# Windowed attention: the mask added by a bf16 product, softmax read from PSUM, gate products ahead of scores

## The chip, the cores and the metric

The kernel runs on one core of one Trainium2 chip. TensorE (PE in the rows; its weight loads are PEld) multiplies matrices into PSUM, VectorE (DVE) and ScalarE (ACT) read PSUM and SBUF, GpSimd (POOL) and SyncE (SP) here mostly prepare constants and start transfers. The metric is device time in microseconds (us), the median of a few executions; one further execution was profiled, and all rows come from it.

## The reference

Two layers of a hybrid block run over 128 context tokens and 256 latent tokens. Each layer has a mixer (grouped-query attention and a convolution branch, merged by sigmoid gates) and a mixture of experts. The change touches the attention alone:

```python
mask = (jnp.abs(qpos[:, None] - kpos[None, :]) <= WINDOW) & (kpos >= 0)[None, :] & (kpos < L)[None, :]
s_loc = jnp.einsum('bqhgd,bkhd->bhgqk', qi, kb).astype(jnp.float32) * scale
s_loc = jnp.where(mask, s_loc, NEG)
s_ctx = jnp.einsum('bqhgd,bchd->bhgqc', qi, kc).astype(jnp.float32) * scale
p = sink_softmax(jnp.concatenate([s_loc, s_ctx], axis=-1), sink).astype(v.dtype)
```

There are 8 heads of 64 features, a window of 128 tokens, NEG = -1e30 and scale = 1/8. A block is 128 query tokens. Context tokens (one block) see each other without a mask. Each of the two latent blocks sees 256 latent keys and 128 cached keys; of these 384 columns only one 128x128 square holds masked places, a triangle in the key block that is not the query's own.

## The kernel before

Everything is placed by hand: each engine has one written order, and semaphores connect them. A layer's attention is cut into 12 units: unit i has query block i // 4 (0 to 3 context, 4 to 11 latent) and heads 2(i % 4) and 2(i % 4) + 1. For every unit TensorE runs:

- `scores(i)` (L1006): one fp32 product for each head. A head has 64 features, so head e = 0 stands on partitions 0 to 63 and e = 1 on 64 to 127; their results go to PSUM banks 0 and 1. An fp32 product shows in the trace as two passes, so a unit has four records.
- `turn_probs(i)` (L1016): transposes of the probabilities, and `pv(i)` (L1031): the product with the values.

Between these stand "fillers", work of the same layer that attention doesn't need: 16 gate products (`wide_split`, L959 to L961, 24 matmuls of 384 columns each) and 8 pieces of the conditioning product (L780, "ada"). The order in unit i is scores(i+1), filler 2i, turn_probs(i), filler 2i+1, pv(i). Filler 12 begins with `mod_cols` (L792), which needs a row that ScalarE copies out (L1529, tile mixtmp).

VectorE runs `soft_a(i)`: scale the scores out of PSUM to the SBUF tile probs (L2120 in context units; L2122, with the mask added, in latent units), signal the two banks free, take the row maximum (L2127) and two small operations (L2128, L2129). ScalarE then runs `exponentials(i)` (L1510, L1512), and VectorE `soft_b(i)`: the sum, the reciprocal (L2135, L2136) and the scaling of probs (L2138), for which turn_probs(i) waits. VectorE's order in unit i is soft_b(i), soft_a(i+1), `lower_gate` in 7 of the 12 units (L2104, the low part of a weight chunk for the next gate product, after ScalarE's high part, L1480), and the unit's share of the convolution's taps (L2088, 9 or 10 of them).

Weights come through a ring of 6 slots of 1 MB. The load of gate chunk g+2 waits until both products of chunk g have read their slot.

Of the kernel before, what the change touches and what calls it, by code (L numbers as in the profile page):

```python
# [24 lines left out]
ALU = mybir.AluOpType  # L25
# [150 lines left out]
def build(nc, A):  # L176
    START, USES, MOE_AT = bank_table()
    ctx = ExitStack()
    with ctx:
# [117 lines left out]
        sel = sb("sel", [P, 8])  # L297
        mask = sb("mask", [P, 2, 3 * P])
        rope = sb("rope", [P, 2, 2, HD])
# [66 lines left out]
        consts_v = sem("consts_v")  # L366
        consts2 = sem("consts2")
        chain_p = sem("chain_p")
        x_in = [sem(f"x_in{t}") for t in range(NT)]
# [375 lines left out]
        def _(pe):  # L745
# [136 lines left out]
            for l in range(DEPTH):  # L882
# [113 lines left out]
                def scores(i):  # L996
                    bk, p = units[i]
                    if i == 0:
                        for st_, q in (("qT", 0), ("qT", 1), ("qT", 2), ("kT", 0), ("kT", 1)):
                            b, n = use(st_, q, l)  # L1000
                            pe.wait_ge(freed[b], n + 1)
                    k0, nk = (0, P) if bk == 0 else (P, 3 * P)
                    for e in range(2):
                        b, n = use("scores", 2 * i + e, l)
                        begin(b, n)
                        pe.matmul(ps[:, b, 0:nk], qT[64 * e:64 * e + 64, p, bk * P:(bk + 1) * P],  # L1006
                                  kT[64 * e:64 * e + 64, p // 2, k0:k0 + nk], start=True, stop=True).then_inc(full[b], 1)

# [29 lines left out]
                scores(0)  # L1038
                for i in range(UNITS):
                    if i + 1 < UNITS:  # L1040
                        scores(i + 1)
                    filler(2 * i)
                    turn_probs(i)
                    filler(2 * i + 1)
                    pv(i)
# [298 lines left out]
        def _(act):  # L1344
# [82 lines left out]
            for l in range(DEPTH):  # L1427
# [78 lines left out]
                def exponentials(i):  # L1506
                    nk = P if i < 4 else 3 * P
                    act.wait_ge(sm_max, l * UNITS + (i + 1))
                    for e in range(2):
                        act.activation(probs[:, i % 2, e, 0:nk], probs[:, i % 2, e, 0:nk], ACT.Exp,  # L1510
                                       bias=st[:, i % 2, e:e + 1], accum_out=st[:, i % 2, 4 + e:5 + e])
                    act.activation(st[:, i % 2, 2:4], st[:, i % 2, 2:4], ACT.Exp).then_inc(sm_exp, 1)  # L1512
# [240 lines left out]
        def _(pool):  # L1753
# [11 lines left out]

            pool.affine_select(out=mask[:, 0, 0:TL], in_=mask[:, 0, 0:TL], compare_op=ALU.is_ge, fill=NEG, base=P,
                               pattern=[[-1, TL]], channel_multiplier=1).then_inc(consts2, 1)
            pool.affine_select(out=mask[:, 1, 0:TL], in_=mask[:, 1, 0:TL], compare_op=ALU.is_ge, fill=NEG, base=0,
                               pattern=[[1, TL]], channel_multiplier=-1).then_inc(consts2, 1)

# [88 lines left out]
        def _(dve):  # L1859
# [19 lines left out]
            dve.tensor_copy(ones_b[:], ones[:])  # L1879
            dve.tensor_copy(before_b[:], before[:])  # L1880
            dve.wait_ge(consts2, 6)
            assert steps[0] == BASE
            steps[0] = 0
# [90 lines left out]
            for l in range(DEPTH):  # L1974
# [132 lines left out]
                def soft_a(i):  # L2107
# [3 lines left out]
                    for b, n in bs:  # L2111
                        dve.wait_ge(full[b], n + 1)
                    if i >= 2:
                        for e in range(2):
                            tb, tn = use("probsT", 2 * (i - 2) + e, l)
                            dve.wait_ge(full[tb], tn + 1)
                    b0 = bs[0][0]
                    pr_ = probs[:, i % 2, :, 0:nk]
                    if bk == 0:
                        ins = dve.tensor_scalar(pr_, ps[:, b0:b0 + 2, 0:nk], HD ** -0.5, None, ALU.mult)  # L2120
                    else:
                        ins = dve.scalar_tensor_tensor(pr_, ps[:, b0:b0 + 2, 0:nk], HD ** -0.5,  # L2122
                                                       mask[:, bk - 1:bk, :].to_broadcast([P, 2, nk]), ALU.mult, ALU.add)
                    ready(ins, freed[b0], bs[0][1] + 1)
                    dve.sem_inc(freed[b0 + 1], 1)
                    s_ = st[:, i % 2, :]
                    link(dve.tensor_reduce(s_[:, 6:8], pr_, AX.X, ALU.max))  # L2127
                    link(dve.scalar_tensor_tensor(s_[:, 0:2], s_[:, 6:8], -1.0, nsink[:, 2 * p:2 * p + 2], ALU.mult, ALU.min))  # L2128
                    dve.tensor_tensor(s_[:, 2:4], s_[:, 0:2], sinkb[:, 2 * p:2 * p + 2], ALU.add).then_inc(sm_max, 1)  # L2129
# [13 lines left out]
                for i in range(UNITS):  # L2143
                    soft_b(i)
                    if i + 1 < UNITS:
                        soft_a(i + 1)
                    for g in GATE_SPLIT_AT[i]:
                        lower_gate(g)
                    if i == MOD2_AT:
                        mod_out(use("mod2", 0, l), 1)  # L2150
                        gate_row(1, slice(0, 64))
                    until = N_EARLY + (CK * KC - N_EARLY) * (i + 1) // UNITS
                    for n_tap in range(taps, until):
                        tap(n_tap)
                    taps = until
# [322 lines left out]
```

## Time and profile before

| what | value |
|---|---|
| time, median of 3 runs | 1196.21 us (1193.14 to 1197.74) |
| the profiled execution's own time | 1193.36 us |
| its span, first to last instruction | 1191.6 us |
| busy share of the span | PE 92%, DVE 54%, ACT 38% |
| attention of layer 0, first scores to the end of the last mod_cols | 110.89 to 233.28 us |
| the same of layer 1 | 685.82 to 808.82 us |

Shares over the span mix stages with different limits. What the change does is decided in the two attention stages, some 245 us together, and there each engine's busy time stands close to the stage's length.

### The profile page before, as it was taken

What the parts mean: (1) busy time and instruction counts of PE and PEld (TensorE: products, weight loads), DVE (VectorE), ACT (ScalarE), POOL (GpSimd) and SP (SyncE); (2) the same over time, 40 slices, a digit from 0 to 9 for tenths busy, and PEclk for the clock granted to TensorE, in tenths of its full rate; (3) what the DMA queues carried; (4) which work ended last, traced back from release to release, by engine and by line L of the source; (5) the groups of instructions that cost most, each with busy time, mean ns of one, the idle gap of its engine ahead of it and who ended that gap; (6) DMA issues with size and microseconds to landing.
All of it is one profiled execution on the core that took longest, in us unless ns stands there. A gap on an engine that the chain in (4) does not pass through costs nothing.

```text
span 1191.6 us, 18071 instructions
## 1 busy us (share of the span) xinstructions
PE 1096.3 (92%) x6379; PEld 756.0 (63%) x6380; DVE 639.9 (54%) x1270; ACT 454.3 (38%) x815; POOL 70.9 (6%) x84
## 2 busy tenths in 40 slices
PE   3999889999998999899989988999999999999993
PEld 1799667768873444555469967775987554445551
DVE  0466899876550002554464779997647000245456
ACT  2434666454431122122254265765333221112224
POOL 2000000000100000100230000000001000000006
PEclk9999999999998999899999998999999999999996
DMA  7833655633598999999943364554117999999971
GB/s 305 293 111 126 246 211 203 219 109 109 206 409 340 391 382 418 416 420 421 389 151 107 124 224 170 212 213 177 38 60 295 355 410 424 419 418 419 422 326 54
DMA packets 84821, 319.94 MB, mean 268 GB/s; under 512 B 9409, under 2 KB 41569, under 8 KB 53452
## 3 DMA queue, kind: packets, MB, share of 16 engines
q1 hardware_dynamic: 77104, 302.25, 65.4%
q10 hardware_dynamic: 4428, 9.30, 2.1%
q0 software_dynamic: 3200, 7.26, 1.6%
q8 instruction: 49, 0.80, 0.3%
q14 instruction: 40, 0.33, 0.1%
HBM read 316.54 MB, written 8.95 MB: 273 GB/s over the span
## 4 chain that ended last, share of the span: by engine, by line
PE 59%; DVE 22%; DMA 10%; issue 6%; ACT 2%; DVEq 1%; POOL 0%; SPq 0%; POOLq 0%; ACTq 0%
PE ps L820 10%; PE ps L853 9%; DVE conv L2088 7%; PE ps L823 6%; PE ps L907 5%; PE ps L959 3%; PE ps L960 3%; PE ps L961 3%; PE ps L1173 3%; DMA back_rows<-expert_rows,row_at 3%; DMA ring<-in_w_in 2%; DMA ring<-in_w_e_up 2%; DMA ring<-in_w_ada 2%; DVE w_lo L2104 2%; PE ps L1081 2%
## 5 line engine op out<-in xcount | busy, mean ns | idle before, releaser
L1939 DVE TENSOR_TENSOR hid<-silu,ps 128x256 f32<-128x256 f32 (+1 forms) x32 | 14.8, 463 | 229.7 <-PE ps L820 117.9
L2088 DVE SCALAR_TENSOR_TENSOR conv<-ub,dw,conv 128x414 f32<-128x414 f32 x240 | 137.1, 644 | 0.1
L961 PE MATMUL ps<-h_hi,w_lo 128*128 128x384 f32 x384 | 130.1, 339 | 0.0
L820 PE MATMUL ps<-second,xgT 128*64 128x256 f32 x896 | 106.5, 386 | 4.1 <-issue 4.0
L820 PEld LDWEIGHTS ps<-second,xgT 128*64 128x64 f32 x896 | 65.8, 138 | 45.8 <-issue 20.8
L959 PE MATMUL ps<-h_hi,gate_hi 128*128 128x384 f32 x256 | 90.4, 353 | 0.3 <-DVE w_lo L2104 0.3
L1963 DVE SCALAR_TENSOR_TENSOR nat<-ps,weight,nat 128x512 f32<-128x512 f32 x96 | 66.2, 745 | 41.8 <-PE ps L879 41.8
L960 PE MATMUL ps<-h_lower,gate_hi 128*128 128x384 f32 x256 | 86.9, 339 | 0.0
L961 PEld LDWEIGHTS ps<-h_hi,w_lo 128*128 128x128 f32 x384 | 73.0, 190 | 0.0
L1405 ACT ACTIVATE hidT<-ps 128x256 f32<-128x256 f32 (+1 forms) x32 | 13.4, 417 | 153.4 <-PE ps L838 153.4
L853 PE MATMUL ps<-ring,hidT 128*64 128x512 f32 (+1 forms) x256 | 70.3, 610 | 1.2 <-issue 0.5
L820 PE MATMUL ps<-ring,xgT 128*64 128x256 f32 x576 | 66.3, 381 | 1.5 <-DMA ring<-in_w_e_gate 1.2
L853 PE MATMUL ps<-second,hidT 128*64 128x512 f32 (+1 forms) x256 | 65.2, 596 | 1.2 <-issue 1.1
L907 PE MATMUL ps<-ring,hT 128*128 128x256 f32 x288 | 62.9, 379 | 0.1
L780 PE MATMUL ps<-ring,condT 128*32 128x512 f32 x384 | 49.9, 634 | 12.4 <-DMA ring<-in_w_ada 12.4
L1947 DVE TENSOR_TENSOR orow_lo<-ps,orow_hi 64x512 fp32r<-64x512 f32 (+1 forms) x40 | 27.6, 689 | 60.2 <-ACT orow_hi L1425 55.1
L820 PEld LDWEIGHTS ps<-ring,xgT 128*64 128x64 f32 x576 | 43.3, 137 | 26.1 <-issue 8.6
L907 PEld LDWEIGHTS ps<-ring,hT 128*128 128x128 f32 x288 | 54.4, 190 | 7.8 <-issue 0.5
L959 PEld LDWEIGHTS ps<-h_hi,gate_hi 128*128 128x128 f32 x256 | 49.2, 192 | 6.1 <-issue 3.6
L853 PEld LDWEIGHTS ps<-ring,hidT 128*64 128x64 f32 (+1 forms) x256 | 24.8, 150 | 39.4 <-issue 37.9
L960 PEld LDWEIGHTS ps<-h_lower,gate_hi 128*128 128x128 f32 x256 | 49.3, 193 | 0.0
L1425 ACT ACTIVATE orow_hi<-ps 64x512 fp32r<-64x512 f32 (+1 forms) x40 | 23.7, 592 | 59.8 <-PE ps L853 59.3
(292 smaller groups left out, 2050.9 us busy)
## 6 DMA issues: line engine op xcount, KB each, us to landing
ring<-in_w_ada SPq DMA_DIRECT2D x48, 1024.0 KB, 7.9
second<-in_w_e_gate SPq DMA_DIRECT2D x32, 1024.0 KB, 11.4
second<-in_w_e_up SPq DMA_DIRECT2D x32, 1024.0 KB, 12.5
ring<-in_w_e_gate SPq DMA_DIRECT2D x32, 1024.0 KB, 15.6
second<-in_w_e_down SPq DMA_DIRECT2D x32, 1024.0 KB, 15.9
ring<-in_w_e_up SPq DMA_DIRECT2D x32, 1024.0 KB, 16.0
ring<-in_w_e_down SPq DMA_DIRECT2D x32, 1024.0 KB, 13.6
ring<-in_w_in SPq DMA_DIRECT2D x30, 1024.0 KB, 9.6
```

The lines of the kernel that those rows point to most:

```text
L780: last = pe.matmul(ps[32 * j:32 * j + 32, b, :], condT[:, k, :], rows[:, j * 512:(j + 1) * 512], start=(k == 0), stop=(k == KD - 1))
L820: last = pe.matmul(ps[64 * hh:64 * hh + 64, b, 0:256], rows[:, k, 0:64], slots[at][:, o:o + 256], start=(k == 0), stop=(k == KD - 1))
L823: last = pe.matmul(ps[:, b, :], rows[:, k, :], slots[at][:, kk * 512:(kk + 1) * 512], start=(k == 0), stop=(k == KD - 1))
L853: last = pe.matmul(out, cols, slots[4 + part][:, o:o + 512], start=(k == 0), stop=(k == KE - 1))
L907: last = pe.matmul(ps[:, b, 0:256], hT[:, k, t * P:(t + 1) * P], ring[slot_of(l, "qkv", c, 0)][:, k * 256:(k + 1) * 256], start=(k == 0), ...
L959: pe.matmul(ps[:, b, 0:T], upper, hi[:, k, 0:T], start=(k == 0), stop=False)
L960: pe.matmul(ps[:, b, 0:T], upper, lower_rhs(k), start=False, stop=False)
L961: last = pe.matmul(ps[:, b, 0:T], lower[:, o:o + P], hi[:, k, 0:T], start=False, stop=(k == k_tiles - 1))
L1173: last = pe.matmul(ps[:, b, 0:HALF], part[:, t, k * P:(k + 1) * P], place[:, t, half_at * HALF:(half_at + 1) * HALF], start=(i == 0), stop ...
L1947: dve.tensor_tensor(orow_lo[a:z, o:o + 512], ps[a:z, 5 + h, :], orow_hi[a:z, o:o + 512].bitcast(F32), ALU.subtract).then_inc(fr[5 + h], 1)
L1963: dve.scalar_tensor_tensor(sums, ps[:, b, :], weight[:, t, bass.ds(at, 1)], sums, ALU.mult, ALU.add).then_inc(fr[b], 1)
L2088: dve.scalar_tensor_tensor(conv[:, i, :], src, w, conv[:, i, :], ALU.mult, ALU.add).then_inc(tapped, 1)
```

## The change

The scaled copy of the scores is dropped. VectorE takes the maximum from PSUM, ScalarE's exponential reads PSUM with the scale folded in and frees the banks itself. The mask becomes a second product in latent units: a bf16 identity times a bf16 tile of 0 and NEG, accumulated onto the one 128-column block that needs it. TensorE's order becomes filler 2i, scores(i+1), turn_probs(i), filler 2i+1, pv(i). VectorE's becomes soft_b(i), lower_gate, half of the taps, soft_a(i+1), the other half.

```diff
--- before.py
+++ after.py
@@ -295,7 +295,9 @@
         before_b = sb("before_b", [P, P], BF16)
         chosen_b = sb("chosen_b", [P, NT, NE], BF16)
         sel = sb("sel", [P, 8])
-        mask = sb("mask", [P, 2, 3 * P])
+        mask = sb("mask", [P, 2, P])
+        mask_b = sb("mask_b", [P, 2, P], BF16)
+        ident_b = sb("ident_b", [P, P], BF16)
         rope = sb("rope", [P, 2, 2, HD])
         eps = sb("eps", [P, 1])
         warm = sb("warm", [P, 1])
@@ -365,6 +367,7 @@
         consts = sem("consts")
         consts_v = sem("consts_v")
         consts2 = sem("consts2")
+        masked = sem("masked")
         chain_p = sem("chain_p")
         x_in = [sem(f"x_in{t}") for t in range(NT)]
         fn_in = sem("fn_in")
@@ -1003,8 +1006,14 @@
                     for e in range(2):
                         b, n = use("scores", 2 * i + e, l)
                         begin(b, n)
-                        pe.matmul(ps[:, b, 0:nk], qT[64 * e:64 * e + 64, p, bk * P:(bk + 1) * P],
-                                  kT[64 * e:64 * e + 64, p // 2, k0:k0 + nk], start=True, stop=True).then_inc(full[b], 1)
+                        last = pe.matmul(ps[:, b, 0:nk], qT[64 * e:64 * e + 64, p, bk * P:(bk + 1) * P],
+                                         kT[64 * e:64 * e + 64, p // 2, k0:k0 + nk], start=True, stop=(bk == 0))
+                        if bk > 0:
+
+                            pe.wait_ge(masked, 1)
+                            far = slice(P, 2 * P) if bk == 1 else slice(0, P)
+                            last = pe.matmul(ps[:, b, far], ident_b[:], mask_b[:, bk - 1, :], start=False, stop=True)
+                        last.then_inc(full[b], 1)
 
                 def turn_probs(i):
                     bk, p = units[i]
@@ -1037,9 +1046,9 @@
                 stay_busy(b, 5)
                 scores(0)
                 for i in range(UNITS):
+                    filler(2 * i)
                     if i + 1 < UNITS:
                         scores(i + 1)
-                    filler(2 * i)
                     turn_probs(i)
                     filler(2 * i + 1)
                     pv(i)
@@ -1507,8 +1516,9 @@
                     nk = P if i < 4 else 3 * P
                     act.wait_ge(sm_max, l * UNITS + (i + 1))
                     for e in range(2):
-                        act.activation(probs[:, i % 2, e, 0:nk], probs[:, i % 2, e, 0:nk], ACT.Exp,
-                                       bias=st[:, i % 2, e:e + 1], accum_out=st[:, i % 2, 4 + e:5 + e])
+                        b, n = use("scores", 2 * i + e, l)
+                        act.activation(probs[:, i % 2, e, 0:nk], ps[:, b, 0:nk], ACT.Exp, scale=HD ** -0.5,
+                                       bias=st[:, i % 2, e:e + 1], accum_out=st[:, i % 2, 4 + e:5 + e]).then_inc(freed[b], 1)
                     act.activation(st[:, i % 2, 2:4], st[:, i % 2, 2:4], ACT.Exp).then_inc(sm_exp, 1)
 
                 def filler_out(j):
@@ -1763,10 +1773,10 @@
             pool.affine_select(out=before[:], in_=before[:], compare_op=ALU.is_gt, fill=0.0, base=0,
                                pattern=[[1, P]], channel_multiplier=-1).then_inc(consts, 1)
 
-            pool.affine_select(out=mask[:, 0, 0:TL], in_=mask[:, 0, 0:TL], compare_op=ALU.is_ge, fill=NEG, base=P,
-                               pattern=[[-1, TL]], channel_multiplier=1).then_inc(consts2, 1)
-            pool.affine_select(out=mask[:, 1, 0:TL], in_=mask[:, 1, 0:TL], compare_op=ALU.is_ge, fill=NEG, base=0,
-                               pattern=[[1, TL]], channel_multiplier=-1).then_inc(consts2, 1)
+            pool.affine_select(out=mask[:, 0, :], in_=mask[:, 0, :], compare_op=ALU.is_ge, fill=NEG, base=0,
+                               pattern=[[-1, P]], channel_multiplier=1).then_inc(consts2, 1)
+            pool.affine_select(out=mask[:, 1, :], in_=mask[:, 1, :], compare_op=ALU.is_ge, fill=NEG, base=0,
+                               pattern=[[1, P]], channel_multiplier=-1).then_inc(consts2, 1)
 
             pool.affine_select(out=sel[:].rearrange("p (j c) -> p j c", c=2), in_=sel[:].rearrange("p (j c) -> p j c", c=2),
                                compare_op=ALU.not_equal, fill=1.0, base=0,
@@ -1878,7 +1888,9 @@
             dve.wait_ge(consts, 3)
             dve.tensor_copy(ones_b[:], ones[:])
             dve.tensor_copy(before_b[:], before[:])
+            dve.tensor_copy(ident_b[:], ident[:])
             dve.wait_ge(consts2, 6)
+            dve.tensor_copy(mask_b[:], mask[:]).then_inc(masked, 1)
             assert steps[0] == BASE
             steps[0] = 0
 
@@ -2110,22 +2122,10 @@
                     bs = [use("scores", 2 * i + e, l) for e in range(2)]
                     for b, n in bs:
                         dve.wait_ge(full[b], n + 1)
-                    if i >= 2:
-                        for e in range(2):
-                            tb, tn = use("probsT", 2 * (i - 2) + e, l)
-                            dve.wait_ge(full[tb], tn + 1)
                     b0 = bs[0][0]
-                    pr_ = probs[:, i % 2, :, 0:nk]
-                    if bk == 0:
-                        ins = dve.tensor_scalar(pr_, ps[:, b0:b0 + 2, 0:nk], HD ** -0.5, None, ALU.mult)
-                    else:
-                        ins = dve.scalar_tensor_tensor(pr_, ps[:, b0:b0 + 2, 0:nk], HD ** -0.5,
-                                                       mask[:, bk - 1:bk, :].to_broadcast([P, 2, nk]), ALU.mult, ALU.add)
-                    ready(ins, freed[b0], bs[0][1] + 1)
-                    dve.sem_inc(freed[b0 + 1], 1)
                     s_ = st[:, i % 2, :]
-                    link(dve.tensor_reduce(s_[:, 6:8], pr_, AX.X, ALU.max))
-                    link(dve.scalar_tensor_tensor(s_[:, 0:2], s_[:, 6:8], -1.0, nsink[:, 2 * p:2 * p + 2], ALU.mult, ALU.min))
+                    link(dve.tensor_reduce(s_[:, 6:8], ps[:, b0:b0 + 2, 0:nk], AX.X, ALU.max))
+                    link(dve.scalar_tensor_tensor(s_[:, 0:2], s_[:, 6:8], -HD ** -0.5, nsink[:, 2 * p:2 * p + 2], ALU.mult, ALU.min))
                     dve.tensor_tensor(s_[:, 2:4], s_[:, 0:2], sinkb[:, 2 * p:2 * p + 2], ALU.add).then_inc(sm_max, 1)
 
                 def soft_b(i):
@@ -2142,15 +2142,18 @@
                 taps = N_EARLY
                 for i in range(UNITS):
                     soft_b(i)
+                    for g in GATE_SPLIT_AT[i]:
+                        lower_gate(g)
+                    until = N_EARLY + (CK * KC - N_EARLY) * (i + 1) // UNITS
+                    half = (taps + until) // 2
+                    for n_tap in range(taps, half):
+                        tap(n_tap)
                     if i + 1 < UNITS:
                         soft_a(i + 1)
-                    for g in GATE_SPLIT_AT[i]:
-                        lower_gate(g)
                     if i == MOD2_AT:
                         mod_out(use("mod2", 0, l), 1)
                         gate_row(1, slice(0, 64))
-                    until = N_EARLY + (CK * KC - N_EARLY) * (i + 1) // UNITS
-                    for n_tap in range(taps, until):
+                    for n_tap in range(half, until):
                         tap(n_tap)
                     taps = until
 
```

How the written orders move, with tiles named as in the code (a number behind a tile is its copy). First TensorE in unit 4 of a layer, from the end of unit 3's pv to the transposes of unit 4; before:

```order
L1031 MATMUL ps<-probsT,qkv 64x128 x2
L1006 MATMUL ps<-kT,qT 128x384 x2
L780 MATMUL ps<-ring,condT 32x512 x8
L1016 MATMUL ps<-ident,probs 128x128 x6
L959 MATMUL ps<-h_hi,gate_hi 128x384
L960 MATMUL ps<-h_lower,gate_hi 128x384
```

and of the changed kernel, whose line numbers are a few higher:

```order
L1040 MATMUL ps<-probsT,qkv 64x128 x2
L783 MATMUL ps<-ring,condT 32x512 x8
L1009 MATMUL ps<-kT,qT 128x384
L1015 MATMUL ps<-mask_b,ident_b 128x128
L1009 MATMUL ps<-kT,qT 128x384
L1015 MATMUL ps<-mask_b,ident_b 128x128
L1025 MATMUL ps<-ident,probs 128x128 x6
L962 MATMUL ps<-h_hi,gate_hi 128x384
```

The scores of unit 5 moved behind the filler (the conditioning product on condT), and each head's product is now followed by a mask product. Next TensorE where unit 5 ends and unit 6 begins, at mod_cols (the product on mixtmp); before:

```order
L1031 MATMUL ps<-probsT,qkv 64x128 x2
L1031 MATMUL ps<-probsT,cache_v_sb 64x128
L1031 MATMUL ps<-probsT,qkv 64x128 x2
L1031 MATMUL ps<-probsT,cache_v_sb 64x128
L1006 MATMUL ps<-kT,qT 128x384 x2
L792 MATMUL ps<-sel,mixtmp 128x8 x4
L959 MATMUL ps<-h_hi,gate_hi 128x384
```

and now:

```order
L783 MATMUL ps<-ring,condT 32x512 x8
L1040 MATMUL ps<-probsT,qkv 64x128 x2
L1040 MATMUL ps<-probsT,cache_v_sb 64x128
L1040 MATMUL ps<-probsT,qkv 64x128 x2
L1040 MATMUL ps<-probsT,cache_v_sb 64x128
L795 MATMUL ps<-sel,mixtmp 128x8 x4
L962 MATMUL ps<-h_hi,gate_hi 128x384
```

No scores stand ahead of mod_cols any more; they follow the gate product behind it. Last VectorE, from the end of unit 3's softmax to that of unit 4; before:

```order
L2138 TENSOR_SCALAR probs<-probs,st 128x128 x2
L2122 SCALAR_TENSOR_TENSOR probs<-ps,mask 128x768
L2127 TENSOR_REDUCE st<-probs 128x2
L2128 SCALAR_TENSOR_TENSOR st<-st,nsink 128x2
L2129 TENSOR_TENSOR st<-st,every 128x2
L2104 TENSOR_TENSOR w_lo_66<-ring,gate_hi 128x2048
L2088 SCALAR_TENSOR_TENSOR conv<-ub,dw,conv 128x414 x9
L2135 TENSOR_TENSOR st<-st 128x2
L2136 RECIPROCAL st<-st 128x2
L2138 TENSOR_SCALAR probs<-probs,st 128x384 x2
```

and now:

```order
L2138 TENSOR_SCALAR probs<-probs,st 128x128 x2
L2116 TENSOR_TENSOR w_lo_66<-ring,gate_hi 128x2048
L2100 SCALAR_TENSOR_TENSOR conv<-ub,dw,conv 128x414 x4
L2127 TENSOR_REDUCE st<-ps 128x2
L2128 SCALAR_TENSOR_TENSOR st<-st,nsink 128x2
L2129 TENSOR_TENSOR st<-st,every 128x2
L2100 SCALAR_TENSOR_TENSOR conv<-ub,dw,conv 128x414 x5
L2135 TENSOR_TENSOR st<-st 128x2
L2136 RECIPROCAL st<-st 128x2
L2138 TENSOR_SCALAR probs<-probs,st 128x384 x2
```

The pass that wrote probs from PSUM is gone, the reduction reads PSUM, and lower_gate and 4 taps come ahead of it.

## Rows read from the trace of the kernel before

**Rows 1.** The page: busy time by engine, and the chain that ended last by engine.

```profile
PE 1096.3 (92%) x6379; PEld 756.0 (63%) x6380; DVE 639.9 (54%) x1270; ACT 454.3 (38%) x815; POOL 70.9 (6%) x84
PE 59%; DVE 22%; DMA 10%; issue 6%; ACT 2%; DVEq 1%; POOL 0%; SPq 0%; POOLq 0%; ACTq 0%
```

**Rows 2.** Stretches: length, busy PE, PEld, DVE, ACT, POOL, then clock, DMA share, GB/s.

```profile
156.86:233.28 76.42, 73.39 (x504) 59.48 (x505) 73.48 (x137) 49.65 (x89) 2.53 (x5) 1.00 0.56 198
731.99:739.00 7.01, 7.01 (x35) 6.76 (x37) 6.80 (x13) 5.25 (x10) 0.00 (x0) 0.76 0.51 214
739.00:808.82 69.82, 67.99 (x473) 54.32 (x470) 66.77 (x125) 44.51 (x80) 2.53 (x5) 1.00 0.55 196
```

**Rows 3.** VectorE in layer 0, units 4 to 10: groups by line (busy us, mean ns).

```profile
L2088 DVE SCALAR_TENSOR_TENSOR conv<-ub,dw,conv 128x414 f32<-128x414 f32 x75 | 42.8, 643 | 0.0
L2127 DVE TENSOR_REDUCE st<-probs 128x2 f32<-128x768 f32 x8 | 7.6, 954 | 1.2
L2122 DVE SCALAR_TENSOR_TENSOR probs<-ps,mask 128x768 f32<-128x768 f32 x8 | 7.6, 950 | 0.0
```

**Rows 4.** TensorE's waits from unit 4 on, timeline of both layers (start, us; idle before).

```profile
156.86 0.87 PE L1016 MATMUL ps<-ident,probs 128*128 128x128 f32 x6 [2.99 <-DVE probs L2138]
172.84 1.03 PE L792 MATMUL ps<-sel,mixtmp 128*128 128x8 f32 x8 [0.20 <-ACT mixtmp L1529]
188.02 0.87 PE L1016 MATMUL ps<-ident,probs 128*128 128x128 f32 x6 [1.26 <-DVE probs L2138]
218.35 0.87 PE L1016 MATMUL ps<-ident,probs 128*128 128x128 f32 x6 [1.57 <-DVE probs L2138]
...
731.99 1.50 PE L1016 MATMUL ps<-ident,probs 128*128 128x128 f32 x6 [2.96 <-DVE probs L2138]
793.89 0.88 PE L1016 MATMUL ps<-ident,probs 128*128 128x128 f32 x6 [1.57 <-DVE probs L2138]
```

**Rows 5.** TensorE around one unit's scores in layer 0, timeline in narrow windows.

```profile
193.89 0.27 PE L1031 MATMUL ps<-probsT,cache_v_sb 128*64 128x128 f32 x1
194.09 0.59 PE L1006 MATMUL ps<-kT,qT 64*128 64x384 f32 x2
194.51 0.49 PE L1006 MATMUL ps<-kT,qT 64*128 64x384 f32 x2
194.94 0.44 PE L959 MATMUL ps<-h_hi,gate_hi 128*128 128x384 f32 x1
195.22 0.34 PE L960 MATMUL ps<-h_lower,gate_hi 128*128 128x384 f32 x1
```

**Rows 6.** TensorE: fp32 of 384 columns over 236.15 to 246.47; bf16 of 512 columns.

```profile
L936 PE MATMUL ps<-mix,ring 128*128 128x384 f32 x32 | 10.5, 486 | 0.0
...
37.66 1.03 PE L756 MATMUL ps<-ones_b 128*128 128x512 bf16 x4
```

**Rows 7.** Layer 0 ahead of unit 3: TensorE, the chain that ended last, VectorE.

```profile
111.98 0.54 PE L1006 MATMUL ps<-kT,qT 64*128 64x128 f32 x4 [0.60 <-DVE probs L2120]
...
121.31 14.18 DMA ring<-in_w_in
135.51 1.92 ACT gate_hi L1480
...
131.14 0.42 DVE L2120 TENSOR_SCALAR probs<-ps 128x256 f32<-128x256 f32 x1
137.45 2.29 DVE L2104 TENSOR_TENSOR w_lo<-ring,gate_hi 128x2048 fp32r<-128x2048 f32 x1 [4.94 <-ACT gate_hi L1480]
```

**Rows 8.** ScalarE: exponential and a PSUM reader (145 to 233 us); mixtmp's copy.

```profile
L1510 ACT ACTIVATE probs<-probs,st 128x384 f32<-128x384 f32 x16 | 9.7, 609 | 0.1
L1519 ACT ACTIVATE mix<-ps 128x384 f32<-128x384 f32 x12 | 5.9, 491 | 11.9 <-PE ps L961 11.7
...
172.12 0.57 ACT L1529 ACTIVATE mixtmp<-ps 128x512 f32<-128x512 f32 x1
```

**Rows 9.** VectorE's first wait after the constants at the start.

```profile
18.90 0.16 DVE L1893 RECIPROCAL rstd<-rms 128x1 f32<-128x1 f32 x1 [11.11 <-ACT rms L1377]
```

## The prediction

> **What bounds the kernel now.** I read the page first: TensorE is busy for most of the span and holds most of the chain that ended last, VectorE a fifth of it [rows 1]. That average hides the two attention stages, so next came the stretches from unit 4's transposes to the stage's end [rows 2]: there TensorE is busy 73.39 of 76.42 us in layer 0 and VectorE 73.48. In layer 1 TensorE is busy 75.00 (7.01 + 67.99) of 76.83. Two engines are full at once, and this decides the case. VectorE seems to set the pace, because the waits that TensorE has left are for its L2138 [rows 4]: 2.99, 1.26 and 1.57 us in layer 0, 2.96 and 1.57 in layer 1. But between those waits TensorE runs without a gap. So time taken off VectorE is worth at most these waits, and time put on TensorE shows in full once they are gone.
>
> **VectorE's side.** In each latent unit one pass of 0.95 us over 768 columns goes (L2122), the reduction stays [rows 3]. The reduction now reads PSUM; the removed pass read the same columns from PSUM in 0.95, the reduction from SBUF also takes 0.95, so I keep 0.95 (bounds 0.9 to 1.1; VectorE will have time over). Of units 6 to 11, in the stretch of [rows 2], this takes 6 x 0.95 = 5.7 from 73.48: about 68 us of work are left for a stretch that gets longer.
>
> **TensorE's side: the mask product.** In [rows 5] the four passes of one unit's scores start in twos: both heads' first passes at 194.09, both second ones at 194.51, and the gate product at 194.94. The heads stand on different halves of the partitions and run side by side. A pass of 384 fp32 columns alone takes 10.32 / 32 = 0.32 us in a stream [rows 6]. So the block of 0.85 (194.09 to 194.94) is 0.42 + 0.43: two passes of 0.32, with 0.10 more at its start and 0.11 more at its end, where the array changes from one shape of product to another (64 rows by 128, whole, 128 by 64).
>
> The changed order is head 0, mask, head 1, mask. A mask product takes all 128 rows, which both heads need, so I expect that head 1 can't start beside head 0. A head alone costs 0.10 + 2 x 0.32 + 0.11 = 0.85, what both cost now. A mask product streams 128 bf16 columns: four of 512 take 1.03 [rows 6], so 0.06. Its weights at the start of a new shape cost between nothing and the 0.10 of fp32; I take 0.05, as it is a bf16 tile. With 0.11 behind it the first costs 0.22; the second is followed by transposes of its own shape and costs 0.11. The gate product ahead of the scores now ends in a change of shape too, 0.11. Together 0.85 + 0.22 + 0.85 + 0.11 + 0.11 - 0.85 = **1.29 us more TensorE in a latent unit**. Bounds: 0.12 if both heads still overlap and only the masks' streams are added; 0.55 if the heads run singly but changes of shape cost nothing (4 x 0.32 + 2 x 0.06 - 0.85); 1.7 if each of the four changes costs another 0.10.
>
> The Trainium skill, "TensorEngine Tiling (Array Packing)", section Tiling Modes, says that row tiles work independently and in parallel, and that a change of tiling mode, not of tile, drains the engine. That speaks against a whole-array product between two half-array ones, and [rows 5] agree: starts in twos, about 0.1 us lost at each change. The page has no price for the drain; with none, the sum would be that of 0.55 a unit, with the rows' it is that of 1.29.
>
> **Stage by stage, one layer.** Up to unit 4's transposes the stage is set by a load. Gate chunk 2 starts to load when gate product 1 ends (121.31), lands 14.18 later, is split in 1.92 and 2.29, and VectorE stands idle for 4.94 ahead of that [rows 7]. Gate product 0 no longer stands behind scores(1), which waited 0.60 [rows 7]: the load starts 0.6 sooner. But soft_a(3), which ran within that idle time from 131.14 on (two passes of 0.42 and small ones), now comes behind lower_gate and half the taps: it puts about 0.8 back (without its copy), and unit 4's copy takes 1.1 off (0.95 and the gap behind it). Net -0.9 for VectorE; TensorE with its longer blocks for units 4 and 5 gets there less early. I take **-0.5** for each layer (bounds -0.9 and 0).
>
> Behind that TensorE sets the pace. Layer 0 loses its idle 76.42 - 73.39: **-3.03**. Layer 1 loses 76.83 - 75.00: **-1.83**; and as the wait of 2.96 ahead of 731.99 gets short, so does the stretch behind it that ran at a mean granted clock of 0.76 [rows 2]: 7.01 x 0.24 = **-1.7** (bounds 0 and -1.7).
>
> mod_cols is the place where a stall comes back. It waits for ScalarE's copy of mixtmp [rows 8], which stands behind exponentials(6). Before, scores(7) filled 0.85 of that time and 0.20 was left [rows 4]. With scores moved behind the gate product the wait is 0.85 + 0.20 = **+1.05**, in both layers.
>
> Six score blocks (units 6 to 11) lie behind unit 4's transposes: 6 x 1.29 = **+7.74**. The sums: layer 0, -0.5 - 3.03 + 1.05 + 7.74 = +5.26; layer 1, -0.5 - 1.83 - 1.7 + 1.05 + 7.74 = +4.76. Together **+10.0 us**.
>
> **What costs nothing.** The scores' new place behind filler 2i adds no wait by itself: they need the banks that exponentials(i) now frees, and turn_probs(i) right behind them already waits for soft_b(i), which follows the same exponentials. Queued behind are that transpose, filler 2i+1 and pv(i). If exponentials were late, all of them would be (third rival). ScalarE's exponential reads PSUM instead of SBUF: 0.61 us now, while a copy-out of the same size from PSUM takes 0.49 [rows 8]; ScalarE is busy 49.65 of 76.42 [rows 2], so a tenth either way is hidden. The two casts of constants run where VectorE waits 11.11 us for the inputs [rows 9]; without that cover they would cost below a microsecond, once. The wait on the mask's semaphore is met long before. No transfer is added; gate loads follow the gate products, whose turn comes round more slowly.
>
> **Against the time.** The profiled execution took 1193.36 us for a span of 1191.6; plus 10.0 is 1203.4. It is 2.85 below the median of the runs, 1196.21, to which I add the same: **1206.2 us, 0.8% slower**. One half per cent (6.0 us) is about what a measurement of this kernel can tell from no change. As twelve blocks count and the rest sums to -5.46, the change breaks even at 0.46 us a block and is slower by 6.0 from 0.95 on.
>
> **Rivals.** *Not slower: the mask rides along.* The array may keep the heads side by side; [rows 5] show that it takes products out of the written order, since head 1's first pass starts before head 0's second one. At 0.12 a block the sum is 12 x 0.12 - 5.46 = -4.0, 1192.2 us; at 0.55 it is +1.1, 1197.3. It decides for every price below 0.46. Against it: the mask product needs the rows of both heads. Chance 0.20 for a block below 0.95, most of that within half a per cent.
>
> *Faster: VectorE's chain was the true limit.* For it speaks that every wait in [rows 4] but one is for VectorE. It needs a block near 0.12 and mixtmp's copy no later than TensorE, as VectorE's lighter load lets exponentials(6) run sooner: -4.0 - 2.1 = -6.1, 1190.1 us. Against: [rows 2], where TensorE hasn't more to give back, and soft_a, which runs after half the taps. Chance 0.08.
>
> *A wait takes the place of the old ones.* soft_a(i+1) comes later within a unit, so exponentials(i+1) hold ScalarE longer, and the sigmoid and the copies queued behind it hold a PSUM bank that TensorE needs. At 1 us in each of 16 latent units this adds 16: 1222 us. Against: the next use of a gate bank is a whole gate product later, some 4 us. Chance 0.06.
>
> **Range and chances.** The forecast has 0.66, with 1200 to 1213 of its own from the price of a block (0.8 to 1.7: +4 to +15). The range for all: 1195 to 1212, which leaves out most of the first two rivals' low ends and the third. Slower by over 0.5%: most of the forecast and the third rival, 0.67; within 0.5%: the rest of the forecast and most of the first rival, 0.24; faster: 0.09.
>
> **What would show it.** Right: in latent units, records of head 0 and head 1 start about 1 us apart and no longer in twos; the block from the first scores record to the transposes is about 2.0; TensorE's waits for VectorE behind unit 4 are gone, and VectorE now waits for TensorE's scores; mod_cols waits about 1 us. Wrong: starts still in twos, a block below 1.3, or waits of TensorE for ScalarE in most units.

## The result, and the profile after

The changed kernel takes 1206.05 us (median of 4 runs, 1204.32 to 1207.74) against 1195.83 us (four runs, 1193.14 to 1197.74) for the kernel before: a ratio of 1.0089, with a 95% interval from 1.0074 to 1.0103. It is slower, by 10.2 us. The forecast was 1206.2 us. That the two meet is luck, since two errors cancel: in the profiles attention lost 7.85 us, not 10.0, and the other 2.4 us of the 10.2 were lost outside of attention, where the prediction has no term.

The profiled execution took 1206.57 us for a span of 1204.8 us. Its page answers to [rows 1]: busy time by engine, and the chain that ended last.

```profile
PE 1110.0 (92%) x6411; PEld 756.9 (63%) x6412; DVE 623.5 (52%) x1248; ACT 452.5 (38%) x815; POOL 69.5 (6%) x84
...
PE 68%; DVE 13%; DMA 9%; issue 6%; ACT 3%; DVEq 1%; POOL 0%; SPq 0%; ACTq 0%; POOLq 0%
```

VectorE lost 16.4 us of work and its part of the chain fell from 22% to 13%. TensorE took that part over, with 13.7 us more work. The stretches of [rows 2], from unit 4's transposes to the stage's end (columns as there), show where:

```profile
156.92:237.72 80.80, 79.88 (x517) 61.56 (x517) 67.35 (x130) 49.25 (x89) 2.53 (x5) 1.00 0.54 194
735.69:816.44 80.75, 79.83 (x517) 61.51 (x517) 67.35 (x130) 49.26 (x89) 2.54 (x5) 1.00 0.56 198
```

In layer 0 TensorE's work grew from 73.39 to 79.88 us, 6.49 us or 1.08 us for each of the six score blocks. The granted clock was 1.00 in both layers, the upper of its two levels (2.4 GHz). One block of the changed kernel, TensorE's timeline in layer 0, answers to [rows 5]:

```profile
200.96 0.34 PE L964 MATMUL ps<-h_hi,w_lo 128*128 128x384 f32 x1
201.23 0.91 PE L1009 MATMUL ps<-kT,qT 64*128 64x384 f32 x2
202.07 0.23 PE L1015 MATMUL ps<-mask_b,ident_b 128*128 128x128 bf16 x1
202.23 0.91 PE L1009 MATMUL ps<-kT,qT 64*128 64x384 f32 x2
203.07 0.23 PE L1015 MATMUL ps<-mask_b,ident_b 128*128 128x128 bf16 x1
203.14 0.72 PE L1025 MATMUL ps<-ident,probs 128*128 128x128 f32 x5
```

Read the starts: head 0 at 201.23, its mask 0.84 later, head 1 0.16 after that, its mask another 0.84 later, the transposes after 0.07. The heads, which started side by side in [rows 5], stand 1.00 us apart, and the block takes 1.91 us instead of 0.85.

TensorE's waits, timeline of both layers, answer to [rows 4]:

```profile
124.82 0.44 PE L1025 MATMUL ps<-ident,probs 128*128 128x128 f32 x2 [1.14 <-DVE probs L2138]
156.92 0.87 PE L1025 MATMUL ps<-ident,probs 128*128 128x128 f32 x6 [0.71 <-DVE probs L2138]
...
735.69 0.87 PE L1025 MATMUL ps<-ident,probs 128*128 128x128 f32 x6 [0.18 <-DVE probs L2138]
752.69 1.03 PE L795 MATMUL ps<-sel,mixtmp 128*128 128x8 f32 x8 [0.92 <-ACT mixtmp L1539]
```

Behind unit 4 no wait for VectorE is left; the only one is mod_cols', for ScalarE's copy. VectorE now waits for TensorE. These are groups of VectorE and, last, ScalarE in layer 0 from 145 us on, as in [rows 3] and [rows 8]:

```profile
L2116 DVE TENSOR_TENSOR w_lo<-ring,gate_hi 128x2048 fp32r<-128x2048 f32 x5 | 11.4, 2289 | 4.1 <-ACT gate_hi L1489 4.1
L2127 DVE TENSOR_REDUCE st<-ps 128x2 f32<-128x768 f32 x8 | 7.6, 953 | 4.6 <-PE ps L1015 4.6
...
L1520 ACT ACTIVATE probs<-ps,st 128x384 f32<-128x384 f32 x16 | 9.2, 578 | 3.8 <-DVE st L2129 3.7
```

The reduction takes 953 ns from PSUM and took 954 from SBUF. The exponential takes 578 ns from PSUM and took 609 from SBUF.

### The profile page after: what moved, and what is told of

It reads as the page before. It is cut to its first block, busy times and chain, and to the rows that moved or that the text cites. A ratio compares the mean times of both kernels' runs of the same rounds, so it can differ in the third digit from the quotient of the medians.

```text
span 1204.8 us, 18068 instructions
## 1 busy us (share of the span) xinstructions
PE 1110.0 (92%) x6411; PEld 756.9 (63%) x6412; DVE 623.5 (52%) x1248; ACT 452.5 (38%) x815; POOL 69.5 (6%) x84
## 4 chain that ended last, share of the span: by engine, by line
PE 68%; DVE 13%; DMA 9%; issue 6%; ACT 3%; DVEq 1%; POOL 0%; SPq 0%; ACTq 0%; POOLq 0%
PE ps L823 11%; PE ps L856 9%; PE ps L826 6%; PE ps L910 5%; PE ps L962 5%; PE ps L963 5%; PE ps L964 5%; PE ps L1182 3%; DMA ring<-in_w_in 2%; DMA ring<-in_w_ada 2%; DMA ring<-in_w_e_up 2%; PE ps L1009 2%; PE ps L1089 2%; PE ps L1088 2%; PE ps L1090 2%
## 5 line engine op out<-in xcount | busy, mean ns | idle before, releaser
L2116 DVE TENSOR_TENSOR w_lo<-ring,gate_hi 128x2048 fp32r<-128x2048 f32 x16 | 36.6, 2290 | 23.5 <-ACT gate_hi L1489 23.3
```

The source lines that it names most:

```text
L2116: dve.tensor_tensor(w_lo[s][:], ring[s][:], gate_hi[:, g % 2, :].bitcast(F32), ALU.subtract).then_inc(gate_split, 1)
```

## The experiments

All kernels in one table. "Attention" runs from the first scores record of a layer to the first product on conv; "experts" from the first to the last start of a product on xgT, to 0.1 us. Both are read from the profiled execution, in us. The expectations below end the expert stage at the last group of products that a timeline lists, some 3 us earlier: their 240.4 us for the kernel before is 243.6 here. The ratio is to the kernel before, timed in turns on the same chip.

| kernel | attention 0, 1 | experts 0, 1 | median us | ratio, 95% |
|---|---|---|---|---|
| before | 122.39, 123.00 | 246.8, 243.6 | 1195.83 | |
| before again | 122.42, 122.95 | 246.9, 242.5 | 1195.88 | 1.0001 (0.9987 to 1.0014) |
| changed | 126.54, 126.70 | 245.9, 247.8 | 1206.05 | 1.0089 (1.0074 to 1.0103) |
| 1 both heads first | 121.67, 123.50 | 245.7, 248.8 | 1197.83 | 1.0033 (1.0021 to 1.0045) |
| 2 no mask | 121.20, 121.55 | 245.1, 257.0 | 1204.45 | 1.0086 (1.0070 to 1.0103) |
| 3 scores ahead of mod_cols | 125.36, 125.29 | 246.2, 248.9 | 1203.55 | 1.0082 (1.0068 to 1.0097) |
| 4 before, with mask product | 127.18, 125.64 | 245.2, 246.8 | 1203.62 | 1.0084 (1.0070 to 1.0098) |
| 6 as 1, old addresses | 121.29, 123.74 | 245.7, 249.3 | 1198.73 | 1.0026 (1.0014 to 1.0039) |
| 7 as 1, VectorE's order old | 125.96, 128.87 | 246.4, 249.1 | 1207.57 | 1.0112 (1.0093 to 1.0130) |
| 8 as 1, both orders old | 119.56, 119.65 | 244.3, 247.5 | 1192.38 | 0.9984 (0.9972 to 0.9995) |
| 9 as 1, TensorE's order old | 124.88, 124.80 | 246.4, 248.8 | 1202.08 | 1.0061 (1.0046 to 1.0077) |
| 10 before, 32 products at the start | 122.65, 122.85 | 249.1, 247.5 | 1202.72 | 1.0070 (1.0054 to 1.0085) |
| 11 as 8, 96 products at the start | 119.50, 119.64 | 245.4, 245.0 | 1188.42 | 0.9947 (0.9928 to 0.9967) |
| 12 changed, 96 products at the start | 126.35, 126.31 | 246.3, 243.6 | 1202.61 | 1.0067 (1.0049 to 1.0086) |

**1. Both heads first.** The mask products move behind the second head; nothing else changes.

```diff
                     for e in range(2):
...
-                        if bk > 0:
...
-                            last = pe.matmul(ps[:, b, far], ident_b[:], mask_b[:, bk - 1, :], start=False, stop=True)
-                        last.then_inc(full[b], 1)
+                        if bk == 0:
+                            last.then_inc(full[b], 1)
+                    if bk > 0:
...
+                        for e in range(2):
+                            b, n = use("scores", 2 * i + e, l)
+                            pe.matmul(ps[:, b, far], ident_b[:], mask_b[:, bk - 1, :], start=False, stop=True).then_inc(full[b], 1)
```

> The changed kernel with one order swapped: both heads' scores, then both mask products. Theory (the mask between the heads keeps them from running side by side): the first passes of the two heads start within 0.2 us again, the block from the first scores record to the transposes falls from 1.90 us to about 1.0 (0.85 for the heads, 0.16 and 0.07 for the masks, less an edge), and 12 blocks give back about 0.85 each, some 10 us, of which part goes to waits for VectorE that come up again: 1196 to 1200 us. Rival (the new order of VectorE and of TensorE's fillers costs the time, not the place of the mask): block and time hardly change, 1204 to 1207 us.

TensorE's timeline at the same block:

```profile
199.84 0.92 PE L1009 MATMUL ps<-kT,qT 64*128 64x384 f32 x4
200.69 0.28 PE L1018 MATMUL ps<-mask_b,ident_b 128*128 128x128 bf16 x2
200.81 0.82 PE L1027 MATMUL ps<-ident,probs 128*128 128x128 f32 x6
```

Four scores records in 0.85 us, both masks in 0.12: the block takes 0.97 us, not 1.91. Attention is 4.87 and 3.20 us shorter than in the changed kernel, and the ratio falls from 1.0089 to 1.0033, some 6.7 us. Part of the 0.94 us a block went to waits that grew, as expected; mod_cols' is 1.80 us now. The place of the mask product, not the product, carries the loss. The rival is out. But attention is now 0.2 us shorter than before while the time is 4.0 us longer; that led to experiments 5, 6 and 10 to 12.

**2. No mask product at all.**

> The changed kernel without any mask product; the mask is left out of the computation. It gives the floor of the rest of the change. Theory: block 0.85 us, and only about 0.2 us a block below the kernel with both heads first, so 1193 to 1198 us. Rival (orders and PSUM reads cost the time): the mask's own streams of 0.16 and 0.07 go, 12 times 0.23 = 2.8 us, 1203 us.

The attention stages did as the theory said, 2.4 us below experiment 1 over both layers. The time did not: without the mask the router gets other values, and rows go to other experts (the page counts 832 instead of 896 records in one group of expert products), and the expert stage of layer 1 takes 257.0 us. So the time, though it lies near the rival's, says nothing of attention.

**3. Scores ahead of mod_cols again.**

```diff
+                    early = FILLERS[2 * i] == ("gate", 8)
+                    if early:
+                        scores(i + 1)
                     filler(2 * i)
-                    if i + 1 < UNITS:
+                    if i + 1 < UNITS and not early:
                         scores(i + 1)
```

> The changed kernel with the scores of unit 7 put back ahead of filler 12, so that they stand ahead of mod_cols. Theory: mod_cols' wait of 0.93 us for ScalarE's copy is covered by the block of 1.9 us and falls to 0, in both layers: 1.9 us less, 1204 us. Rival: the wait is no loss, since a later wait takes it up; no difference, 1206 us.

TensorE's timeline there:

```profile
174.76 0.23 PE L1015 MATMUL ps<-mask_b,ident_b 128*128 128x128 bf16 x1
174.82 1.01 PE L795 MATMUL ps<-sel,mixtmp 128*128 128x8 f32 x8
```

The wait is gone and attention is 1.18 and 1.41 us shorter than in the changed kernel, somewhat more than the 0.92 of the wait; the rest is not explained. The time moved the same way, but the two intervals overlap, so only the stage shows it.

**4. The kernel before with the mask product.** VectorE keeps its scaled copy, without the mask. TensorE's mask products stand as in the changed kernel; of the edit, set against the kernel before, only VectorE's copy is shown.

```diff
...
-                    if bk == 0:
-                        ins = dve.tensor_scalar(pr_, ps[:, b0:b0 + 2, 0:nk], HD ** -0.5, None, ALU.mult)
-                    else:
-                        ins = dve.scalar_tensor_tensor(pr_, ps[:, b0:b0 + 2, 0:nk], HD ** -0.5,
-                                                       mask[:, bk - 1:bk, :].to_broadcast([P, 2, nk]), ALU.mult, ALU.add)
+                    ins = dve.tensor_scalar(pr_, ps[:, b0:b0 + 2, 0:nk], HD ** -0.5, None, ALU.mult)
```

> The kernel before with one part of the change alone: the mask product on TensorE after each head, VectorE's scaled copy kept (without its mask). Theory: the block grows from 0.85 to 1.90 us, 12 blocks cost 12.6 us, and TensorE's old idle time of 4.9 us behind unit 4 is filled first: 7 to 8 us over the kernel before, about 1203 us; the two heads' first passes start about 1 us apart. Rival (the product rides along, the loss comes from the orders): 12 times 0.23 us less the old idle time, no difference from before.

```profile
198.41 0.91 PE L1009 MATMUL ps<-kT,qT 64*128 64x384 f32 x2
199.25 0.23 PE L1015 MATMUL ps<-mask_b,ident_b 128*128 128x128 bf16 x1
199.41 0.91 PE L1009 MATMUL ps<-kT,qT 64*128 64x384 f32 x2
200.26 0.23 PE L1015 MATMUL ps<-mask_b,ident_b 128*128 128x128 bf16 x1
200.29 0.42 PE L962 MATMUL ps<-h_hi,gate_hi 128*128 128x384 f32 x1
```

This is its timeline at one block: heads 1.00 us apart, as in the changed kernel. Attention is longer by 4.79 and 2.64 us, 7.4 together, as expected. The time is longer by more, 9.8 us over the runs of the kernel before that were timed with it (1193.85 us); the rest lies outside of attention, as in the changed kernel. This one part of the change, with the old orders and the old softmax, costs attention nearly as much as the whole change (7.85 us).

**7, 8 and 9. The two orders, undone apart and together**, all with both heads first.

```diff
                     soft_b(i)
+                    if i + 1 < UNITS:
+                        soft_a(i + 1)
                     for g in GATE_SPLIT_AT[i]:
                         lower_gate(g)
                     until = N_EARLY + (CK * KC - N_EARLY) * (i + 1) // UNITS
-                    half = (taps + until) // 2
-                    for n_tap in range(taps, half):
-                        tap(n_tap)
-                    if i + 1 < UNITS:
-                        soft_a(i + 1)
+                    half = taps
...
```

That is VectorE's part (7 and 8); TensorE's part (8 and 9) puts scores(i+1) ahead of filler 2i again.

> Both heads first, and VectorE's order as before the change: the maximum of the next unit right behind the softmax of this one, ahead of the low parts of the weights and the taps. Theory (the later maximum puts the wait of 1.13 us on unit 1's transposes and part of those on units 3 and 4): these waits fall to the 0.2 us of before, 1 to 2 us less in each layer, 1194 to 1196 us. Rival (the load of gate chunk 2 sets the start of unit 4 whatever stands behind it): unit 4's transposes start at the same distance from the stage's start, no difference, 1198 us.

> Both heads first, and the orders of VectorE and of TensorE as before the change; what is left of it is the mask product and the softmax from PSUM. Theory: as with VectorE's order alone, and mod_cols' wait of 1.80 us is covered by the scores' block of 0.97 us: another 0.9 us less in each layer, 1192 to 1195 us, no slower than before. Rival (VectorE's full order and the scores' waits for banks bring back waits of 1 us and more behind unit 4): 1197 us or more.

> Both heads first, TensorE's order as before the change (scores of the next unit ahead of the filler) and VectorE's new order. With both orders old the kernel is 2.6 us faster than before, with both new 4 us slower, with VectorE's alone old 12.6 us slower. Theory (VectorE's early maximum stalls its queue when the scores come late, which is what the third kernel shows, while a late maximum costs little when the scores are early): 1192 to 1196 us, nearly the time with both old. Rival (the two orders only fit in pairs): as with VectorE's alone old, 1200 us or more.

In 7, waits of VectorE and TensorE in layer 0 from unit 4's transposes to the stage's end (us in total, times, longest):

```profile
DVE st L2129 <- PE ps L1018: 10.9, 3, 5.9
PE ps L1027 <- DVE probs L2140: 5.1, 4, 1.8
```

The early maximum stands at the head of VectorE's queue and waits there 10.9 us for scores that TensorE issues behind a whole filler; the taps behind it are late, then the softmax, and TensorE waits for that. Both expectations for 7 missed this. In 9, the other mixture, TensorE waits itself:

```profile
144.00 1.99 PE L1009 MATMUL ps<-kT,qT 64*128 64x384 f32 x4 [5.15 <-ACT probs L1522]
```

The banks of the scores are now freed by exponentials(3), which wait for a maximum that stands behind lower_gate and half of the taps on VectorE: lower_gate starts at 137.64 us, after 6.18 us of waiting for its weights, and the maximum at 142.65. My theory for 9 fell; the rival is right that the orders fit only in pairs. With both old (8), the stretch from unit 4's transposes on reads:

```profile
154.81:229.52 74.71, 74.71 (x517) 60.59 (x517) 67.28 (x130) 49.15 (x89) 2.53 (x5) 1.00 0.60 211
```

TensorE has not a hundredth idle, at 1.32 us more work than in [rows 2] for six mask pairs, 0.22 each. Attention is 6.2 us shorter than before, but the time only 2.6 us.

**5, 6, 10, 11, 12. Where the rest goes.** Kernel 5 is the kernel before, unchanged. Kernel 6 is kernel 1 with a tile put in, and 10, 11 and 12 add 32, 96 and 96 products that nobody reads, where TensorE waits more than 5 us for its first weights:

```diff
+        sb("unused", [P, 320])
         rope = sb("rope", [P, 2, 2, HD])
```

```diff
             pe.matmul(ps[:, 7, 0:16], crow[:, :], ident[0:16, 0:16], start=True, stop=True).then_inc(full[7], 1)
+            for _ in range(32):
+                pe.matmul(ps[:, 6, 0:16], ident[:].bitcast(BF16)[:, 0:P], ident[:].bitcast(BF16)[:, 0:16], start=True, stop=True)
```

> The kernel before, unchanged, for a second profile and for the spread. The attention stages explain 7.85 of the changed kernel's 10.2 us, and the kernel with both heads first is 4.0 us over before although its attention stages sum to 0.2 us less; in its profile the expert stage of layer 1 is 5.2 us longer than in the profile of before. If that stage only varies from run to run, it is 243 to 245 us here too, instead of 240.4; if the kernels differ, it stays near 240.4 us. Time: no difference from before.

> The kernel with both heads first, with 1280 unused bytes of each partition ahead of the tile rope, so that all later tiles have the addresses that they have in the kernel before (the mask's tiles take 1280 bytes less there). If the addresses cost the 4 us outside of the attention stages: 1194 us, the expert stage of layer 1 back at 240.4 us. If not: no change, 1198 us.

> The kernel before with 32 products of 16 columns more on TensorE, ahead of its second product, where it waits more than 5 us for the first weights; their results are never read. It moves the rest of TensorE's code by as many products as the change adds. Theory (place in the code): in the expert stage of layer 1 TensorE's wait with no releaser, 2.07 and 1.85 us in both profiles of before and 3.3 to 4.8 us in every kernel with mask products, is 3 us or more here, the stage takes 243 to 246 us instead of 240, and the time is 2 to 4 us over before, though attention is unchanged. Rival (the longer stage comes from what the mask products or the attention stages do to the loads): nothing changes, 1194 to 1196 us.

> Both heads first, both orders old, and 96 such products of 16 columns at the start, in the same wait. With the 32 mask products the code is then 128 products, or 256 instructions with their weight loads, longer than before; the trace's instruction transfers are of 16384 bytes, which would be 256 instructions if one takes 64 bytes. Theory (place in the code, repeating with the transfers): the wait with no releaser in the expert stage of layer 1 is back at about 2 us, the stage at 240 us, and the time 2 to 4 us below the kernel without these products, 1188 to 1190 us. Rival: 1192 us, as without them.

> The changed kernel with 96 products of 16 columns more at the start, in TensorE's wait for the first weights, as in the fastest kernel so far; nothing else differs from the changed kernel. It asks how much of the 10.2 us is the place of TensorE's code. Theory (7.85 us from the attention stages, the rest from the code's place): the attention stages stay at 126.5 us each, the wait with no releaser in the expert stage of layer 1 falls from 4.8 to about 2 us and the stage to 241 to 243 us, and the time is 1201 to 1204 us, 0.5 to 0.75% over before. Rival (the remaining 2.4 us are spread over the rest, or noise): 1205 us or more, 0.85% and over.

The expert stage of layer 1 takes 243.6 and 242.5 us in both profiles of before and 246.8 to 249.3 in kernels 1, 3, 4 and 6 to 9 and the changed one; addresses in SBUF make no difference (6 against 1). In each, TensorE has a long wait there without a releaser: 2.07 and 1.85 us before, 3.33 to 5.34 in the others. First the kernel before again (5), then the changed kernel, then 10 and 12, each from its own timeline:

```profile
964.91 1.08 PE L820 MATMUL ps<-second,xgT 128*64 128x256 f32 x8 [1.85 <-issue]
```

```profile
968.39 2.29 PE L823 MATMUL ps<-second,xgT 128*64 128x256 f32 x9 [4.80 <-issue]
```

```profile
963.44 2.83 PE L822 MATMUL ps<-second,xgT 128*64 128x256 f32 x11 [5.01 <-issue]
```

```profile
967.81 0.59 PE L825 MATMUL ps<-second,xgT 128*64 128x256 f32 x2 [0.93 <-issue]
```

32 unread products in an idle stretch make the kernel before 7.8 us slower, with attention unchanged: the wait grows from 1.85 to 5.01 us and the stage from 242.5 to 247.5. With 96 of them the wait in the changed kernel falls to 0.93 us, the stage to 243.6 as before, and the ratio to 1.0067. Its interval overlaps that of the changed kernel, so the stage shows the gain and the time alone does not. With the code brought back to a place like that of before, the change costs 6.8 us by the medians and 8.0 by the ratio, and attention is longer by 7.3, so attention alone can account for it. Kernel 8 gains too and becomes kernel 11, 1188.42 us, the fastest here: 0.53% faster than before and some 17 us faster than the changed kernel. The intervals of 8 and 11 don't overlap.

## Why the prediction was right, and where its sum was not

| term | predicted, layers 0 and 1 | measured |
|---|---|---|
| unit 4's transposes, from the stage's start | -0.5, -0.5 | -0.23, -0.22 |
| TensorE's idle behind them | -3.03, -1.83 | -3.03, -1.83 |
| clock in layer 1 | -1.7 | -1.66 |
| mod_cols | +1.05, +1.05 | +0.92, +0.92 |
| six score blocks | +7.74, +7.74 | +6.49, +6.49 |
| sum | +5.26, +4.76 | +4.15, +3.70 |

The measured values are worked out from the rows above and [rows 2]: 156.92 - 111.18 = 45.74 us against 45.97; the new stretches' 80.80 - 79.88 and 80.75 - 79.83 leave 0.92 of idle, all mod_cols'; layer 1's work grew by 79.83 - 75.00 = 4.83, which is 6.49 less 1.66. The clock's term is thus what is left if layer 1's blocks cost what layer 0's do; that the stretch now runs at a granted clock of 1.00 speaks for it.

**What bounds the kernel** was read rightly. TensorE's waits for VectorE were all that VectorE's 0.95 us a unit could buy behind unit 4, and with them gone TensorE's work shows in full.

**The block** is the mis-sized term. Experiments 1 and 4 show that the product's place does it: with a whole-array product between them the heads run singly. Whether the rows that the mask needs or the change of shape holds head 1 back, no run separates. The prices were 0.84 for a head alone (0.85 predicted), 0.16 for the first mask (0.22), 0.07 for the second (0.11). The change of shape ahead of the scores, 0.11, was put on every unit, though a gate product stands there in only four of six, which makes it 0.07 on the mean. By the starts a block is 1.91 - 0.85 = 1.06 longer, with that 0.07 1.13 us; by TensorE's busy time it is 1.08, and not 1.29. Over twelve blocks the difference from 1.08 is 2.5 us. The Trainium skill, "TensorEngine Tiling (Array Packing)", section Tiling Modes, says that tiles of one mode run in parallel and that a change of mode drains; on the parallel tiles the trace agrees, with 0.85 us for both heads together against 0.84 for each one alone. What a drain costs by itself, no run here isolates.

**Unit 4's start** gave back half of what was said. The later maximum also delays the early units: unit 1's transposes wait 1.14 us, where the kernel before waited 0.23. That this is the reason is argued only: with VectorE's old order (7) unit 4 starts 0.6 us earlier than in experiment 1 in layer 0, but 0.4 later in layer 1.

**mod_cols** went as predicted; experiment 3 takes its wait away.

**What was missing** is a term for all that lies outside of attention: 2.4 us by subtraction (10.2 less 7.85), 3.4 by the medians of the changed kernel and of 12. Experiments 10 to 12 put it down, as far as it was found, to the place of TensorE's code. With the attention terms right, the forecast would have been about 1204. The upper end of the forecast's own range, 1213, doesn't follow from its prices either: at 1.7 us a block the sum gives about 1211.

**The rivals.** "The mask rides along" is false for the order as written and true, at 0.12 us for the pair, when both heads come first. "VectorE's chain was the true limit" failed here, but experiment 8 shows what was in it: at 0.22 us a block the saved pass is worth 6.2 us of attention, until TensorE is full. "A wait takes the place of the old ones" did not happen in the changed kernel. In experiment 9 one of 5.15 us came in layer 0, but for the scores' own banks and not in every unit.

## What to carry to other kernels

Products on halves of the array run side by side only while they follow each other: put a whole-array product behind the pair, not inside it. When work moves on one engine with a fixed order, move its consumer's place on the next engine with it; either half alone cost more than both or none. Before a difference of a few us is put down to a change, run a control that only shifts the code.

## What the runs showed that was not expected

TensorE's time depends on where its code lies. The DMA part of the changed kernel's profile, for the window from 963.6 to 968.4 us in which the wait of 4.80 lies (transfers, MB, share of 16 engines):

```profile
q1 hardware_dynamic: 211, 1.52, 78.0%
...
q8 instruction: 1, 0.02, 1.3%
q14 instruction: 1, 0.01, 0.4%
```

Two transfers of instructions fall into the wait, while the weights of the experts (q1) keep the DMA engines busy. Read in slices of 0.1 us, the one on q8 stands in a fixed relation to the end of the wait (us):

| kernel | slice in which the q8 transfer begins | TensorE goes on | length of its wait |
|---|---|---|---|
| before | 957.6 | 960.05 | 2.07 |
| changed | 966.0 | 968.39 | 4.80 |
| 10 | 961.0 | 963.44 | 5.01 |
| 12 | 965.4 | 967.81 | 0.93 |

In all fourteen profiles TensorE goes on 2.3 to 2.5 us after that transfer, however long it has waited. Other waits without a releaser further on, 1.69 us in 11 and 1.38 in 12, have no such transfer ahead of their end. The wait also stands at a fixed place in the code: counted from the last product on xgT_odd ahead of it, it comes behind 26 TensorE records in both profiles of before, behind 7 in the changed kernel, 5 in kernel 10 and 32 in 11 and 12. So the wait is very likely for the next piece of code. Why that transfer comes so late isn't seen, and no run moved the transfer alone. What is shown by runs is that code added far ahead moves the loss in and out.

The Trainium skill, "Runtime: NRT & Kernel Launch", section Instruction fetch mechanics, says that code is loaded in blocks of 256 instructions and that crossing into the next is mostly hidden. On the block the runs agree roughly: kernels 11 and 12, whose 96 products and the change's 32 make 256 instructions if only weight loads are counted with them, have the wait near its old place, 6 records on, and 50 transfers on q8 where the changed kernel has 49. If the wait is for the next block, "mostly hidden" does not fit the 4.80 us measured here, and the measurement decides.

Two things stay open. In layer 0 the expert stage varies from 244.3 to 249.1 us with no clear link to the code's place, although a like wait stands in it near 480 us: 1.94 and 2.02 us in both profiles of before, 3.22 to 3.78 in the changed kernel and in 1, 3, 4 and 6 to 9, 3.62 in 10, and none there in 11 and 12. And kernel 10's 7.8 us are found only in part: its profile has 3.9 to 5.0 us more than the two of before in the expert stage of layer 1 and 2.2 to 2.3 in that of layer 0.
